# Causal masks of attention added in PSUM by VectorE

## The chip, the cores and the metric

The kernel runs on one core of a Trainium2 chip. A core has TensorE (PE in the profile; PEld is its weight load), VectorE (DVE), ScalarE (ACT), GpSimd (POOL) and SyncE (SP), which run their own instruction streams and meet at semaphores. The metric is the device time of one execution in microseconds. Before the change it is 2550.23 us, the median of 3 runs (2548.23 to 2552.7).

## The reference

One layer of a streaming trunk for 2048 prompt rows and 64 sample rows: adaLN-modulated RMSNorm, one input projection, a Mamba-2 branch beside a forgetting attention (FoX) branch, one output projection, a mixture of 16 experts, a final norm. Only the attention branch is touched:

```python
def one_block(args):                      # H = 8 heads, Dh = 64, blocks of 128 queries
    qi, Fi, pi = args
    s = jnp.einsum('bqhd,bkhd->bhqk', qi.astype(jnp.float32), kf) * scale
    s = s + (jnp.swapaxes(Fi, 1, 2)[..., :, None] - Fk_t[..., None, :])
    s = jnp.where(k_pos[None, None, None, :] <= pi[None, None, :, None], s, NEG_BIG)
    p = jax.nn.softmax(s, axis=-1)
    return jnp.einsum('bhqk,bkhd->bqhd', p, vf)
```

## The kernel before, in words

The stages follow one another: modulation, the SSD branch, the projection for q, k and v, attention, the output projection with the router, the experts, the final norm. `attention` (from L1203) is one block with a stream for each engine.

Each of the 8 heads has five chunks: four of four query tiles (128 queries each) of the prompt, chunk n with 4(n+1) key tiles, and one of a single tile, the sample's, with 5 key tiles. Everything is done twice, in two orientations.

- **Row maxima.** For each query tile the products q k are made with queries on the partitions, in *pieces* of up to 4 key tiles (`piece`, L1421), in one of two PSUM buffers `c_pm`. VectorE takes the maximum of a piece (`reduce`, L1549 or L1551), combines the pieces of a tile (L1555), and when a chunk's tiles are all done makes a diagonal matrix of the negated maxima (L1563, `c_dg`), which TensorE turns into a row (L1437) and VectorE copies into the operand `c_q` (L1578). Pieces run ahead of their use, by almost a chunk to more than one.
- **Scores.** An *item* is one key tile against the chunk's query tiles, keys on the partitions: two products, L1459 and L1465, into one of three PSUM buffers `c_ps`; the second brings the row of maxima in. ScalarE exponentiates it into one of 12 buffers `c_pr` (L1521). GpSimd adds the `c_pr` of a chunk up (L1396, L1399) for the softmax sums. TensorE multiplies by v (L1474), four items at a time, one step later; then come the copy and sum of the halves (L1529, L1586, L1587), the sums (L1481, L1534), the turn (L1488), and the division (L1593, L1597, `c_orow`).
- **Masks.** Where a tile of keys meets the tile of the same queries, the 128x128 block on the diagonal needs the causal mask. For a piece this is a third operand: a product of the identity with `neg_qk_r`, accumulated onto the piece (L1423). For an item it is a product with `neg_ts_r`, between the two score products (L1462). The last four items of each prompt chunk are such diagonal items, with 512, 384, 256 and 128 columns, and the first of the sample's. ScalarE makes the three rounded operands at the start of the stage (L1511 to L1513).

The order is written out by one generator, `program()`, that every engine walks: pieces are placed among the items by `PIECE_LEAD` and `PIECE_RATE`, four items form a step, and the products with v of a step come after the scores of the next. TensorE's score product of item i waits for the exponential of item i-3, and a piece waits for the reduction of the piece two before. Each engine takes its own part of this order strictly in turn.

Of the kernel before, what the change touches and what calls it, by code (L numbers as in the profile page):

```python
# [6 lines left out]
F32R = mybir.dt.float32r  # L7
I32 = mybir.dt.int32
U32 = mybir.dt.uint32
ACT = mybir.ActivationFunctionType  # L10
ALU = mybir.AluOpType
AX = mybir.AxisListType

P = 128
# [1188 lines left out]
def attention(nc, c, a, out_weights):  # L1203

    KR = HD + 2
# [3 lines left out]
    NPS = 3  # L1209
# [3 lines left out]
    units, pieces, items, rounds, steps = [], [], [], [], []  # L1213
    for h in range(H):
        for ch in chunks:
            ci = len(rounds)
            first_unit, first_piece, first_step, first_item = len(units), len(pieces), len(steps), len(items)
            for tile, k0, n, diag in ch:
                ps = range(len(pieces), len(pieces) + (n + 3) // 4)
                for x in ps:  # L1220
                    at = 4 * (x - ps[0])
                    pieces.append(dict(unit=len(units), slot=x - ps[0], at=at, nk=min(4, n - at), last=x == ps[-1]))
                units.append(dict(h=h, tile=tile, k0=k0, diag=diag, pieces=ps))
            nk = max(n for _, _, n, _ in ch)
            for kb in range(nk):
                j0 = next(j for j, (_, _, n, _) in enumerate(ch) if kb < n)
                diag = next((j for j, (_, _, _, d) in enumerate(ch) if d == kb), None)
# [60 lines left out]
    with ExitStack() as ctx:  # L1288
# [4 lines left out]
        km = sb("km", [KR, 2, TK], F32R)  # L1293
# [3 lines left out]
        dg = sb("dg", [P, 2, 4, P], F32R)  # L1297
        ident_r, ones_r = sb("ident_r", [P, P], F32R), sb("ones_r", [P, P], F32R)
        neg_qk_r, neg_ts_r = sb("neg_qk_r", [P, P], F32R), sb("neg_ts_r", [P, P], F32R)
        ot, odd, rinv, orow = sb("ot", [VW, 2, 512]), sb("odd", [HD, 2, 512]), sb("rinv", [P, 4, 1]), sb("orow", [P, 2, NT, HD])  # L1300
# [7 lines left out]
        stored = [sem("stored0"), sem("stored1")]  # L1308
        (pool_consts, dve_consts, masks_ready, m_done, mx_done, nm_ready, dg_ready, row_done, row_ready, s_done, exp_done, pv_done, acc_done,
         odd_out, ot_out, sums_done, sums_out, or_T, rinv_ready, o_ready) = map(sem, (  # L1310
            "pool_consts", "dve_consts", "masks_ready", "m_done", "mx_done", "nm_ready", "dg_ready", "row_done", "row_ready", "s_done",
            "exp_done", "pv_done", "acc_done", "odd_out", "ot_out", "sums_done", "sums_out", "or_T", "rinv_ready", "o_ready"))

        def wait(eng, s, n):

            if n >= 0:
                eng.wait_ge(s, n + 1)
# [3 lines left out]
        NARROW = 4 * P  # L1321

        last_item = [max(i for i, it in enumerate(items) if it["h"] == h) for h in range(H)]

# [77 lines left out]
        def _(pe):  # L1402
            started = set()

            def piece(x):
                pc = pieces[x]
                u = units[pc["unit"]]
                h, s, d, w = u["h"], u["h"] % 2, u["diag"] - pc["at"], pc["nk"]
                if (h, "max") not in started:
                    started.add((h, "max"))  # L1410
                    pe.wait_ge(narrow_max_loaded if h == 0 else max_loaded[s], 16 * N_MAX * (1 if h == 0 else h // 2 + 1))
                    if h == 1:
                        pe.wait_ge(pool_consts, 10)
                if h == 0 and u["tile"] >= 4 and "max rest" not in started:
                    started.add("max rest")
                    pe.wait_ge(max_loaded[0], 16 * N_MAX)
                    pe.wait_ge(pool_consts, 6)
                wait(pe, mx_done, x - 2)
                kc = slice(u["k0"] + pc["at"] * P, u["k0"] + (pc["at"] + w) * P)
                masked = 0 <= d < w  # L1420
                last = pe.matmul(p_m[x % 2][:, 0:w * P], q2[0:KR, s, u["tile"] * P:(u["tile"] + 1) * P], km[:, s, kc], start=True, stop=not masked)  # L1421
                if masked:
                    last = pe.matmul(p_m[x % 2][:, d * P:(d + 1) * P], ident_r[:], neg_qk_r[:], start=False, stop=True)  # L1423
                last.then_inc(m_done, 1)

# [13 lines left out]
            def scores(i):  # L1439
# [6 lines left out]
                h = it["h"]  # L1446
# [12 lines left out]
                pe.matmul(out[:, cols], k1[:, s, kc], q1[:, s, qc], start=True, stop=False)  # L1459
                if it["diag"] is not None:  # L1460
                    d = it["diag"]
                    pe.matmul(out[:, d * P:(d + 1) * P], ident_r[:], neg_ts_r[:], start=False, stop=False)  # L1462
                if it["kb"] == 0:
# [28 lines left out]
            pe.wait_ge(pool_consts, 2)  # L1492
            pe.wait_ge(masks_ready, 1)
            for what, n in program():
# [14 lines left out]
        def _(act):  # L1509
            load_functions(nc, act, LN_EXP)  # L1510
            act.activation(ident_r[:], c.ident[:], ACT.Copy)  # L1511
            act.activation(neg_ts_r[:], c.neg_ts[:], ACT.Copy)
            act.activation(neg_qk_r[:], c.neg_qk[:], ACT.Copy).then_inc(masks_ready, 1)  # L1513
            for what, n in program():
                if what == "scores":
                    it = items[n]
                    cols = columns(it)
                    wait(act, s_done, n)
                    wait(act, pv_done, n - RING)
# [17 lines left out]
        def _(dve):  # L1537
            def reduce(x):
# [6 lines left out]
                if j == 0 and pc["slot"] == 0:  # L1545
                    wait(dve, dg_ready, ci - 2)
                src = p_m[x % 2][:, 0:pc["nk"] * P]
                if many == 1:
# [22 lines left out]
            for what, n in program():  # L1571
                if what == "piece":
                    reduce(n)
                elif what == "row":
                    r = rounds[n]
                    w, q0 = r["n"] * P, r["tile0"] * P
                    wait(dve, row_done, n)
                    dve.tensor_copy(q2[ROW:ROW + 1, r["h"] % 2, q0:q0 + w], p_x[ROW:ROW + 1, 0:w]).then_inc(row_ready, 1)  # L1578
                elif what == "times_v" and items[n]["last"]:
                    ci = items[n]["chunk"]  # L1580
# [1150 lines left out]
```

## Time and profile before

| | |
|---|---|
| median of 3 runs | 2550.23 us |
| span of the profiled execution | 2549.3 us |
| TensorE busy in the span | 2275.2 us, 89% |
| VectorE busy | 1375.2 us, 54% |
| ScalarE busy | 980.2 us, 38% |
| GpSimd busy | 730.9 us, 29% |

The page's rows count an instruction as busy from its start to its end; a TensorE product's end is modelled, so successive products overlap in the rows, and the distance between starts tells the pace. "[0.25 <-DVE c_mx L1551]" behind a row says that the engine sat idle 0.25 us before it and what released it. A row with x3 stands for three instructions one after the other, with the time from the start of the first to the end of the last.

### The profile page before, as it was taken

How to read it: one execution, taken by the hardware profiler on the slowest of the kernel's cores; microseconds unless marked ns; L12 is line 12 of the kernel's file. 1: busy time of each engine (PE TensorE's matmuls, PEld its weight loads, DVE VectorE, ACT ScalarE, POOL GpSimd, SP SyncE). 2: the span in 40 equal slices, each digit the busy share in tenths (PEclk: the TensorE clock that was granted, in tenths of full speed). 3: DMA queues.
4: the chain of work that ended last, by engine and by line, in shares of the span. 5: the costliest groups of instructions: out<-in, count | busy, mean ns of one | idle time of the engine just before them, and what ended most of it. 6: DMA issues, size and time to landing. Idle time of an engine off the chain costs nothing. (4 is left out here: it accounts for less than half of the span.)

```text
span 2549.3 us, 35256 instructions
## 1 busy us (share of the span) xinstructions
PE 2275.2 (89%) x11464; PEld 1762.1 (69%) x11465; DVE 1375.2 (54%) x2803; ACT 980.2 (38%) x1730; POOL 730.9 (29%) x754
## 2 busy tenths in 40 slices
PE   4999999689999699999996999849999999999970
PEld 2899998467778556656654877638888888888850
DVE  2688888620110366666654677642355562435667
ACT  2566665311111135555555433222133451223443
POOL 0001110000000357777774012121323342223330
PEclk8999999799999689999997999869999999999995
DMA  6422221477763645555503644253567884557867
GB/s 224 176 78 87 74 79 55 161 238 251 261 211 112 150 105 106 107 108 105 104 16 125 198 150 133 96 209 96 177 196 241 283 286 118 150 139 237 278 209 280
DMA packets 191554, 408.40 MB, mean 160 GB/s; under 512 B 66490, under 2 KB 73960, under 8 KB 188032
## 3 DMA queue, kind: packets, MB, share of 16 engines
q1 hardware_dynamic: 153968, 272.98, 34.1%
q0 software_dynamic: 26704, 93.99, 13.5%
q10 hardware_dynamic: 10784, 40.18, 4.3%
q8 instruction: 54, 0.88, 0.1%
q14 instruction: 44, 0.36, 0.0%
HBM read 296.57 MB, written 110.53 MB: 160 GB/s over the span
## 5 line engine op out<-in xcount | busy, mean ns | idle before, releaser
L1399 POOL TENSOR_TENSOR c_acc<-c_acc,c_pr 128x512 f32<-128x512 f32 (+3 forms) x320 | 340.0, 1062 | 75.8 <-ACT c_pr L1521 35.0
L1521 ACT ACTIVATE c_pr<-c_ps,neg_f 128x512 f32<-128x512 f32 (+2 forms) x360 | 207.7, 594 | 162.9 <-PE c_ps L1465 157.7
L1551 DVE TENSOR_REDUCE c_mx<-c_pm 128x1 f32<-128x512 f32 (+3 forms) x304 | 178.8, 613 | 58.6 <-PE c_pm L1421 40.1
L256 PE MATMUL p_zx<-wa_hi,ah_hi 128*128 128x432 f32 x408 | 155.3, 381 | 11.4 <-DVE wa_lo L251 6.2
L1421 PE MATMUL c_pm<-c_km,c_q 66*128 66x512 f32 (+1 forms) x336 | 145.1, 448 | 22.0 <-DMA c_km<-f_k 16.2
L1474 PE MATMUL c_po<-c_pr,c_vv 128*64 128x512 f32 (+3 forms) x720 | 151.5, 523 | 0.0
L256 PE MATMUL x_pd<-x_d_hi,x_m_hi 128*128 128x512 f32 x344 | 141.1, 410 | 11.4 <-DVE x_m_lo L2513 11.4
L257 PE MATMUL p_zx<-wa_lo,ah_hi 128*128 128x432 f32 x408 | 149.7, 367 | 0.0
L258 PE MATMUL p_zx<-wa_hi,ah_lo 128*128 128x432 f32 x408 | 149.0, 365 | 0.0
L2426 ACT ACTIVATE x_sg<-x_pg 128x512 f32<-128x512 f32 x42 | 25.1, 597 | 318.7 <-PE x_pg L258 253.8
L628 POOL TENSOR_TENSOR yskip<-xs,params 128x512 f32<-128x512 f32 x17 | 25.9, 1522 | 419.0 <-ACT xs L557 419.0
L1459 PE MATMUL c_ps<-c_q,c_k 128*128 128x512 f32 (+2 forms) x360 | 136.7, 381 | 2.9 <-DMA c_vv<-in_cache_v_dram 2.9
L257 PE MATMUL x_pd<-x_d_lo,x_m_hi 128*128 128x512 f32 x344 | 137.5, 400 | 0.0
L258 PE MATMUL x_pd<-x_d_hi,x_m_lo 128*128 128x512 f32 x344 | 137.2, 399 | 0.0
L1465 PE MATMUL c_ps<-c_q,c_k 97*128 97x512 f32 (+2 forms) x360 | 136.3, 380 | 0.5 <-DVE c_q L1578 0.5
L256 PE MATMUL x_pu<-x_u_hi,x_x_hi 128*128 128x512 f32 x336 | 136.7, 407 | 0.0
L2301 POOL DMA_INDIRECT x<-x_out,x_dst x43 | 81.3, 1892 | 186.5 <-DVE x_out L2521 181.4
L256 PE MATMUL x_pg<-x_g_hi,x_x_hi 128*128 128x512 f32 x336 | 134.1, 399 | 0.8 <-DVE x_x_lo L2503 0.8
L258 PE MATMUL x_pg<-x_g_hi,x_x_lo 128*128 128x512 f32 x336 | 133.9, 398 | 0.0
L257 PE MATMUL x_pg<-x_g_lo,x_x_hi 128*128 128x512 f32 x336 | 133.8, 398 | 0.0
L1184 DVE SCALAR_TENSOR_TENSOR b_lo<-b_pu,b_hi 128x512 fp32r<-128x512 f32 (+1 forms) x40 | 24.4, 611 | 201.7 <-ACT b_hi L1123 201.7
L257 PE MATMUL x_pu<-x_u_lo,x_x_hi 128*128 128x512 f32 x336 | 133.1, 396 | 0.0
(394 smaller groups left out, 5704.2 us busy)
## 6 DMA issues: line engine op xcount, KB each, us to landing
x_raw_g<-in_w_gate_dram SPq DMA_DIRECT2D x32, 1024.0 KB, 7.4
x_raw_u<-in_w_up_dram SPq DMA_DIRECT2D x32, 1024.0 KB, 8.3
x_raw_d<-in_w_down_dram ACTq DMA_DIRECT2D x30, 1024.0 KB, 8.7
b_wa<-in_w_ada_dram POOLq DMA_DIRECT2D x16, 1024.0 KB, 6.9
c_k<-k_hi SPq DMA_DIRECT2D x14, 672.0 KB, 13.5
h_hi<-ah_hi SPq DMA_DIRECT2D x17, 512.0 KB, 2.6
h_lo<-ah_lo SPq DMA_DIRECT2D x17, 512.0 KB, 3.5
d_mix<-mix SPq DMA_DIRECT2D x17, 512.0 KB
```

The costliest lines, as they stand in the source:

```text
L256: pe.matmul(out, a_hi, b_hi, start=start, stop=False)
L257: pe.matmul(out, a_hi, b_lo, start=False, stop=False)
L258: return pe.matmul(out, a_lo, b_hi, start=False, stop=stop)
L628: pool.tensor_tensor(heads(yskip[:]), heads(xs[:]), wide(c.params[:, 3 * H:4 * H]), ALU.mult).then_inc(skip_ready, 1)
L1399: pool.tensor_tensor(acc[:, ci % 2, cols], acc[:, ci % 2, cols], pr[:, i % RING, cols], ALU.add).then_inc(acc_done, 1)
L1421: last = pe.matmul(p_m[x % 2][:, 0:w * P], q2[0:KR, s, u["tile"] * P:(u["tile"] + 1) * P], km[:, s, kc], start=True, stop=not masked)
L1459: pe.matmul(out[:, cols], k1[:, s, kc], q1[:, s, qc], start=True, stop=False)
L1465: pe.matmul(out[:, cols], k2[0:ROW + 1, s, kc], q2[0:ROW + 1, s, qc], start=False, stop=True).then_inc(s_done, 1)
L1474: pe.matmul(p_o[ci % 2][half * HD:(half + 1) * HD, cols], vv[:, it["h"] % 2, it["key"], :], pr[:, i % RING, cols], start=it["kb"] < 2, sto ...
L1521: act.activation(pr[:, n % RING, cols], p_s[n % NPS][:, cols], ACT.Exp, bias=c.neg_f[:, it["h"], it["key"]:it["key"] + 1]).then_inc(exp_do ...
L1551: dve.tensor_reduce(mx[:, u % 2, pc["slot"]:pc["slot"] + 1], src, AX.X, ALU.max).then_inc(mx_done, 1)
L2301: nc.gpsimd.indirect_dma_start(out=c.x2, out_offset=bass.IndirectOffsetOnAxis(ap=dst[:, 0:1], axis=0), in_=out[:], in_offset=None, compute ...
```

## The change

The two products with the identity are left out, with the operands made for them. VectorE adds the mask to the block in PSUM instead: for a piece just before its reduction, with a wait for that addition's own end in between; for a diagonal item at its place in the common order, as soon as the scores are done. ScalarE waits for that addition where it waited for the scores.

```diff
-                masked = 0 <= d < w
-                last = pe.matmul(p_m[x % 2][:, 0:w * P], q2[...], km[:, s, kc], start=True, stop=not masked)
-                if masked:
-                    last = pe.matmul(p_m[x % 2][:, d * P:(d + 1) * P], ident_r[:], neg_qk_r[:], start=False, stop=True)
-                last.then_inc(m_done, 1)
+                pe.matmul(p_m[x % 2][:, 0:w * P], q2[...], km[:, s, kc], start=True, stop=True).then_inc(m_done, 1)
...
-                if it["diag"] is not None:
-                    d = it["diag"]
-                    pe.matmul(out[:, d * P:(d + 1) * P], ident_r[:], neg_ts_r[:], start=False, stop=False)
...
-            pe.wait_ge(masks_ready, 1)
...
-            act.activation(ident_r[:], c.ident[:], ACT.Copy)
-            act.activation(neg_ts_r[:], c.neg_ts[:], ACT.Copy)
-            act.activation(neg_qk_r[:], c.neg_qk[:], ACT.Copy).then_inc(masks_ready, 1)
...
-                    wait(act, s_done, n)
+                    if it["diag"] is None:
+                        wait(act, s_done, n)
+                    else:
+                        act.wait_ge(scores_masked, masked_items.index(n) + 1)
...
+                if x in masked_pieces:                      # in VectorE's reduce(x), after its wait for m_done
+                    d = units[u]["diag"] - pc["at"]
+                    block = p_m[x % 2][:, d * P:(d + 1) * P]
+                    dve.tensor_tensor(block, block, c.neg_qk[:], ALU.add).then_inc(piece_masked, 1)
+                    dve.wait_ge(piece_masked, masked_pieces.index(x) + 1)
...
+                elif what == "scores" and items[n]["diag"] is not None:    # in VectorE's loop over program()
+                    d = items[n]["diag"]
+                    block = p_s[n % NPS][:, d * P:(d + 1) * P]
+                    wait(dve, s_done, n)
+                    dve.tensor_tensor(block, block, c.neg_ts[:], ALU.add).then_inc(scores_masked, 1)
```

## Rows read from the trace of the kernel before

**Rows 1.** The page's first part: busy us, share of the span, instructions.

```profile
PE 2275.2 (89%) x11464; PEld 1762.1 (69%) x11465; DVE 1375.2 (54%) x2803; ACT 980.2 (38%) x1730; POOL 730.9 (29%) x754
```

**Rows 2.** Stretches: length, busy us of PE, PEld, DVE, ACT, POOL, clock, DMA.

```profile
904.00:1345.00 441.00, 427.43 (x2117) 261.84 (x2117) 286.34 (x590) 231.63 (x407) 332.10 (x329) 0.99 0.42 89
1132.26:1191.23 58.97, 57.32 (x290) 35.32 (x288) 40.00 (x81) 31.29 (x56) 45.16 (x46) 1.00 0.47 97
1191.23:1250.20 58.97, 57.32 (x289) 35.34 (x288) 39.19 (x81) 31.25 (x56) 45.35 (x46) 1.00 0.48 98
```

**Rows 3.** Timeline of TensorE, an unmasked item: start us, us, instruction.

```profile
1137.38 0.40 PE L1459 MATMUL c_ps<-c_q,c_k 128*128 128x512 f32 x1
1137.61 0.40 PE L1465 MATMUL c_ps<-c_q,c_k 97*128 97x512 f32 x1
1137.85 0.40 PE L1421 MATMUL c_pm<-c_km,c_q 66*128 66x512 f32 x1
```

**Rows 4.** Waits from 900 to 1340: us in total, times, longest.

```profile
PEld c_pm L1421 <- DVE c_mx L1551: 29.5, 77, 1.7
```

**Rows 5.** Groups of instructions from 640 to 1420: the products with masks.

```profile
L1423 PE MATMUL c_pm<-c_neg_qk_r,c_ident_r 128*128 128x128 f32 x136 | 33.8, 248 | 0.0
L1462 PE MATMUL c_ps<-c_neg_ts_r,c_ident_r 128*128 128x128 f32 x136 | 33.0, 243 | 0.0
```

**Rows 6.** Timeline of TensorE, diagonal step of chunk 0.

```profile
1132.26 0.40 PE L1459 MATMUL c_ps<-c_q,c_k 128*128 128x512 f32 x1
1132.49 0.22 PE L1462 MATMUL c_ps<-c_neg_ts_r,c_ident_r 128*128 128x128 f32 x1
1132.55 0.45 PE L1465 MATMUL c_ps<-c_q,c_k 97*128 97x512 f32 x1
1132.83 0.40 PE L1421 MATMUL c_pm<-c_km,c_q 66*128 66x512 f32 x1
...
1134.03 0.50 PE L1421 MATMUL c_pm<-c_km,c_q 66*128 66x512 f32 x1
1134.37 0.23 PE L1459 MATMUL c_ps<-c_q,c_k 128*128 128x128 f32 x1
```

**Rows 7.** Timeline of TensorE behind a masked piece.

```profile
1111.31 0.22 PE L1423 MATMUL c_pm<-c_neg_qk_r,c_ident_r 128*128 128x128 f32 x1
1111.37 0.45 PE L1459 MATMUL c_ps<-c_q,c_k 128*128 128x512 f32 x1
1111.65 0.40 PE L1465 MATMUL c_ps<-c_q,c_k 97*128 97x512 f32 x1
```

**Rows 8.** Groups of VectorE by form: busy us, mean ns.

```profile
L690 DVE SCALAR_TENSOR_TENSOR seg<-p_h,e_in,neg_ts 128x128 f32<-128x128 f32 x136 | 36.4, 330 | 0.5 <-PE p_h L441 0.5
L1551 DVE TENSOR_REDUCE c_mx<-c_pm 128x1 f32<-128x128 f32 x32 | 9.2, 287 | 10.5 <-PE c_pm L1423 10.5
L1587 DVE TENSOR_TENSOR c_ot<-c_po,c_odd 64x128 f32<-64x128 f32 x8 | 2.3, 282 | 4.9 <-ACT c_odd L1529 4.9
```

**Rows 9.** Timeline of VectorE: reductions in diagonal steps of chunks 0, 1 and 3.

```profile
1133.30 1.96 DVE L1551 TENSOR_REDUCE c_mx<-c_pm 128x1 f32<-128x512 f32 x3
...
1143.24 1.97 DVE L1551 TENSOR_REDUCE c_mx<-c_pm 128x1 f32<-128x512 f32 x3
...
1183.58 1.15 DVE L1551 TENSOR_REDUCE c_mx<-c_pm 128x1 f32<-128x512 f32 x2
```

**Rows 10.** Timeline of VectorE, second step of chunk 3.

```profile
1171.41 0.54 DVE L1551 TENSOR_REDUCE c_mx<-c_pm 128x1 f32<-128x384 f32 x1
1171.98 0.15 DVE L1555 TENSOR_REDUCE c_nm<-c_mx 128x1 fp32r<-128x2 f32 x1
1172.06 1.28 DVE L1551 TENSOR_REDUCE c_mx<-c_pm 128x1 f32<-128x512 f32 x2
```

**Rows 11.** Timeline of ScalarE, diagonal step of chunk 0.

```profile
1133.03 1.64 ACT L1521 ACTIVATE c_pr<-c_ps,neg_f 128x512 f32<-128x512 f32 x3 [0.37 <-PE c_ps L1465]
```

**Rows 12.** Timeline of TensorE, second step of chunk 3.

```profile
1172.00 0.50 PE L1421 MATMUL c_pm<-c_km,c_q 66*128 66x512 f32 x1 [0.25 <-DVE c_mx L1551]
```

**Rows 13.** Timeline of GpSimd in the last head.

```profile
1328.71 14.31 POOL L1399 TENSOR_TENSOR c_acc<-c_acc,c_pr 128x512 f32<-128x512 f32 x11
```

More of the change, by code:

```diff
@@ L1297, in attention @@
         dg = sb("dg", [P, 2, 4, P], F32R)
-        ident_r, ones_r = sb("ident_r", [P, P], F32R), sb("ones_r", [P, P], F32R)
-        neg_qk_r, neg_ts_r = sb("neg_qk_r", [P, P], F32R), sb("neg_ts_r", [P, P], F32R)
+        ones_r = sb("ones_r", [P, P], F32R)
         ot, odd, rinv, orow = sb("ot", [VW, 2, 512]), sb("odd", [HD, 2, 512]), sb("rinv", [P, 4, 1]), sb("orow", [P, 2, NT, HD])
@@ L1308, in attention @@
         stored = [sem("stored0"), sem("stored1")]
-        (pool_consts, dve_consts, masks_ready, m_done, mx_done, nm_ready, dg_ready, row_done, row_ready, s_done, exp_done, pv_done, acc_done,
+        (pool_consts, dve_consts, piece_masked, scores_masked, m_done, mx_done, nm_ready, dg_ready, row_done, row_ready, s_done, exp_done, pv_done, acc_done,
          odd_out, ot_out, sums_done, sums_out, or_T, rinv_ready, o_ready) = map(sem, (
-            "pool_consts", "dve_consts", "masks_ready", "m_done", "mx_done", "nm_ready", "dg_ready", "row_done", "row_ready", "s_done",
+            "pool_consts", "dve_consts", "piece_masked", "scores_masked", "m_done", "mx_done", "nm_ready", "dg_ready", "row_done", "row_ready", "s_done",
             "exp_done", "pv_done", "acc_done", "odd_out", "ot_out", "sums_done", "sums_out", "or_T", "rinv_ready", "o_ready"))
@@ L1321, in attention @@
         NARROW = 4 * P
+        masked_items = [i for i, it in enumerate(items) if it["diag"] is not None]
+        masked_pieces = [x for x, pc in enumerate(pieces) if 0 <= units[pc["unit"]]["diag"] - pc["at"] < pc["nk"]]
         last_item = [max(i for i, it in enumerate(items) if it["h"] == h) for h in range(H)]
@@ L1407, in piece @@
                 u = units[pc["unit"]]
-                h, s, d, w = u["h"], u["h"] % 2, u["diag"] - pc["at"], pc["nk"]
+                h, s, w = u["h"], u["h"] % 2, pc["nk"]
                 if (h, "max") not in started:
@@ L1419, in piece @@
                 kc = slice(u["k0"] + pc["at"] * P, u["k0"] + (pc["at"] + w) * P)
-                masked = 0 <= d < w
-                last = pe.matmul(p_m[x % 2][:, 0:w * P], q2[0:KR, s, u["tile"] * P:(u["tile"] + 1) * P], km[:, s, kc], start=True, stop=not masked)
-                if masked:
-                    last = pe.matmul(p_m[x % 2][:, d * P:(d + 1) * P], ident_r[:], neg_qk_r[:], start=False, stop=True)
-                last.then_inc(m_done, 1)
+                pe.matmul(p_m[x % 2][:, 0:w * P], q2[0:KR, s, u["tile"] * P:(u["tile"] + 1) * P], km[:, s, kc], start=True, stop=True).then_inc(m_done, 1)
             emptied = [None, -1]
```

## The prediction

> **What bounds the kernel now.** I read the busy times first: TensorE is busy 89% of the span, VectorE 54% [rows 1]. That is a mean over stages, and only attention is touched, so the table by stretches comes next. There TensorE is busy 427 of 441 us at a granted clock of 0.99, GpSimd 332 and VectorE 286; one head in steady state takes 58.97 us and looks like the next one [rows 2]. A busy TensorE is not a full one, though: the ends of products are modelled. So I read the starts in the timeline. Where nothing waits, a 512-wide product starts 0.23 us after the one before it [rows 3], but again and again the starts are further apart, and the waits name one cause above others: the product that fills a maxima buffer waits 29.5 us, 77 times, for VectorE's reduction of the buffer two pieces back [rows 4]. The reader is to see two engines coupled through small rings (two buffers c_pm, three c_ps), each now ahead, now behind. What TensorE saves counts only where it is behind; what VectorE gets counts only where TensorE waits for it.
>
> **What goes.** 136 products for the maxima and 136 for the scores [rows 5]: 17 and 17 per head. Their busy means of 248 and 243 ns are latencies. Their price is the distance between starts. An unmasked item goes 0.23 + 0.24 [rows 3]; the masked one of the same width goes 0.23 + 0.06 + 0.28, to the next start [rows 6], so 0.10 more. After a masked piece, 0.06 for the product and 0.28 instead of 0.23 for the next [rows 7]: 0.11. I take 0.11 for all 34, which is 3.8 us a head and 30 us in eight heads, were TensorE alone the limit. The Trainium skill (TensorE: Matmul & The Clock Gate, "Wait — 56ns, not 53.3ns?") gives 55.6 ns from start to start for 128 columns; by it alone the products would be worth 15 us. The rows show the 0.06 and, behind it, another 0.05 on the following product. The three ScalarE copies that made the masks TensorE could read, and the wait for them, go too; attention's first product was not the last to be held by them (the loads are), so nothing.
>
> **What comes, and its price.** 272 VectorE additions of 128x128, one input and the output in PSUM. No VectorE operation of the kernel writes PSUM in that way, so bounds: from below, 0.28 us (an addition with one PSUM input and 128 columns, 282 ns; a reduction over 128 columns of PSUM, 287) less the 0.08 by which instructions that wait for nothing overlap; from above 0.33, the mean of an operation that reads 128x128 from PSUM, the same table `neg_ts` and a scalar [rows 8]; and since a write to PSUM is not seen, as far as 0.42, if the 128 columns had to pass once more ((0.69 - 0.29) x 128 / 384 = 0.13, from the reductions of 512 and 128 columns). I take 0.28, nearest in kind. Between instructions: three reductions of 0.69 end after 1.96 instead of 2.07 [rows 9], so a score's mask put into a full queue costs 0.20. A piece's mask is followed by a wait for its own end, and the small reduction that waits for its predecessor starts 0.03 after it (0.54 from 1171.41, next at 1171.98 [rows 10]); so 0.31. The skill (VectorE: DVE Perf Modes, "The DRAIN you can't avoid") says that a semaphore between chained operations costs nothing extra; by that the piece's mask would cost 0.20, and all 136 together 15 us less of VectorE's time, some 0.3 us a head on the path. The rows differ, and I go by them. In all, 17 x 0.20 + 17 x 0.31 = 8.7 us a head; VectorE goes from 40 busy in 59 to 49. It fits, on average. The waits decide.
>
> **A new wait.** The exponential of a diagonal item waited for TensorE; now for TensorE and then for VectorE, in order behind the reductions queued there, sometimes behind the assembly of the output. Behind the exponential waits the score product three items on, since there are three c_ps buffers.
>
> I went through one head from 1132.26 on, row after row: a step is four items of scores, with the pieces between them, then the products with v of the step before.
> - *Diagonal step of chunk 0.* VectorE is on the output of the chunk before and starts three reductions at 1133.30 [rows 9], each 0.67 on. The first item's scores were exponentiated from 1133.03, 0.69 each [rows 11]. Now its mask comes behind the first reduction, to 1134.18, the exponential ends at 1134.91, and the fourth item, which starts at 1134.37 [rows 6], starts at 1134.96. That piece ahead of it waited for VectorE already (1134.03), so earlier savings are lost. With 0.05 saved at the item itself: **+0.53**.
> - *Diagonal step of chunk 1*, ten us later, has the same order: three reductions from 1143.24, 1.97 us [rows 9], with rinv and orow in front. The fourth item is held in the same way: **+0.52**.
> - *Diagonal step of chunk 2.* VectorE has no backlog. Seven products less save 0.8, but the fourth item now waits for the first one's exponential: **-0.35** only.
> - *Diagonal step of chunk 3.* The reductions start behind orow, at 1183.58 [rows 9]; the first item's mask ends 0.88 after that, its exponential 0.73 later, so the fourth item starts at about 1185.24 instead of 1185.02. Of the 0.3 that three products less would have given by there nothing is left, and 0.05 is saved at the item itself: **+0.17**.
> - *Second step of chunk 3.* VectorE comes from c_ot; the 384-wide masked reduction (1171.41), one of 512 and a masked one of 512 follow without a pause, and the piece at 1172.00 waits for the first of them [rows 10, 12]. Two masks of 0.31 lie in this chain before the last piece of the step can start, less what the ready time and an existing gap give: **+0.43**.
> - *The other six steps* have a slack of 0.2 to 3 us at the buffers and a masked piece or two each: 0.10 to 0.14 stays of each, less where the next piece waits anyway (once 0.2 lost): -0.24, -0.31, -0.06, -0.09, -0.23, -0.22 (with the sample step), **-1.15** together.
>
> Sum of a head: 0.53 + 0.52 - 0.35 + 0.17 + 0.43 - 1.15 = +0.15 us of 58.97. Seven such periods: +1. In the first head the clock is partly the lower level and loads hold it, and VectorE sets the rate of the early pieces; a coarse count of the same kind gives between -0.5 and +2. In the second half of the last head there are no pieces, and GpSimd's sums run without a break, 11 in 14.3 us [rows 13]; the exponentials wait for them, so neither saving nor mask counts. Nothing outside attention changes. Forecast +1.5 us: the profiled span was 2549.3, the median of the three runs stands 0.9 over it, so 2550.2 + 1.5 = **2551.7**.
>
> **Rivals.**
> - *R1, slower: VectorE's queue becomes the bound.* If an addition in PSUM takes 0.42, or each wait for an exponential after it costs 0.15 more than I gave, every place above loses: the diagonal steps of chunks 0, 1 and 3 lose 0.14 each, chunk 2's 0.3, the second step of chunk 3 0.4 (two masks and a score's), and the pieces with 0.2 of slack 0.3: 1.4 us a head, 11 in all, 2563. It decides from about 0.34 us per addition on, where those 1.4 us come to half and the 0.2% is passed. For it: 77 waits for VectorE already [rows 4]; in order queues behind the output's assembly. Against: 19 us of 59 idle on VectorE.
> - *R2, faster: most of the saving lands.* If the additions cost 0.20 to 0.25 in effect, or the queue is freer when the diagonal items come (an orow or c_ot earlier as TensorE runs ahead), the two stalls of 0.5 shrink to 0.2 and the chain of chunk 3 to 0.1: -0.8 to -1.5 us a head, 6 to 12 us, so about 2542. For it: TensorE's share [rows 2]. Against: the reductions' start in rows 9 is set by ScalarE's copy of the last products, thus by TensorE itself; being earlier moves both.
> - *R3, the clock.* With fewer products TensorE could lose the granted 1.00 that it has in the steady heads [rows 2]; one head at the lower of its two levels would add tens of us. No stretch of a steady head shows a fall though TensorE waits in it, so 2%.
>
> **The numbers.** Within 0.2% (about 5 us, what a measurement of this kernel can tell): mine, 46%. Slower by more: R1 with its milder forms, 29%, R3 with 2%: 31%. Faster: R2, 23%. Mine alone would be 2547 to 2556. For 8 in 10 I reach to most of R2 and R1: 2540 to 2566.
>
> **What would show it.** In the profile after: the addition at 0.28 us, VectorE's busy time up by about 75 us; no L1423 or L1462 products; the head at 58.97 +- 0.5; the score products of the fourth item of each of the first two diagonal steps waiting for ScalarE (few such waits now), 0.5 us each; the waits of c_pm's products for VectorE up from 29.5 us to some 35 to 40. Wrong if the addition is 0.4 or more, if the head moves over 1 us, or if the clock of the steady heads falls.

## The result, and the profile after

The changed kernel takes 2570.89 us (median of 6 runs, 2567.15 to 2575.27) where the kernel before takes 2552.33 in the same comparison (6 runs, 2548.23 to 2559.41): 1.0076 of it, 95% interval 1.0065 to 1.0087. The forecast was 2551.7 in a range of 2540 to 2566: no change forecast, 0.76% slower measured, outside the range.

The profiled span is 2572.2 us against 2549.3. Attention, from the first product of a piece to the start of the last `orow`, takes 532.9 instead of 511.8 us. The other 1.8 us lie outside it, where the code is the same and the profiles of the other kernels below (but for the one without masks) spread over 11 us. First the page's busy line, which answers to [rows 1]:

```profile
PE 2270.7 (88%) x11192; PEld 1729.8 (67%) x11193; DVE 1441.1 (56%) x3075; ACT 978.6 (38%) x1727; POOL 724.7 (28%) x754
```

TensorE is busy 4.5 us less in all, VectorE 66 more. By stretches, as in [rows 2] (length; busy us of PE, PEld, DVE, ACT, POOL; granted clock; DMA): attention, then heads 3, 4 and 5 (counted from 0), then three pieces of head 4:

```profile
904.00:1345.00 441.00, 405.77 (x1784) 224.87 (x1784) 336.23 (x814) 217.15 (x385) 308.52 (x313) 0.97 0.41 86
...
1079.16:1142.88 63.72, 58.75 (x255) 32.70 (x254) 47.58 (x116) 31.16 (x56) 44.31 (x45) 0.95 0.44 90
1142.88:1206.20 63.32, 58.96 (x256) 32.86 (x254) 48.12 (x116) 31.07 (x56) 44.54 (x45) 0.95 0.44 90
1206.20:1267.28 61.08, 56.08 (x255) 31.05 (x254) 47.46 (x116) 31.09 (x56) 44.37 (x45) 1.00 0.46 94
1171.00:1178.00 7.00, 5.19 (x27) 3.03 (x26) 5.75 (x15) 2.55 (x5) 4.94 (x6) 1.00 0.00 0
1178.00:1185.00 7.00, 6.97 (x21) 3.90 (x20) 3.24 (x9) 3.00 (x5) 4.58 (x5) 0.58 0.01 2
1185.00:1192.00 7.00, 6.87 (x25) 3.21 (x23) 6.50 (x12) 2.98 (x5) 4.74 (x4) 0.93 0.00 0
```

Two losses can be read here. A head at full clock takes 61.0 to 61.1 us instead of 58.97: TensorE's busy time fell by 1.2 us, but its idle time rose from 1.65 to 5.0. And two of the heads, 3 and 4, are longer still, 63.7 and 63.3, at a mean clock of 0.95. The last three lines show where: in the first of them TensorE is busy 5.19 of 7 us, the next one has a clock of 0.58 (between the levels of 1.2 and 2.4 GHz), then it comes back. Before, none of the heads after the first had such a stretch. The first head has one such stretch more too; it grew from 88.05 to 92.13.

The additions (groups: instructions; busy us, mean ns) took what was expected of them, 0.29 us:

```profile
L1543 DVE TENSOR_TENSOR c_pm<-c_pm,neg_qk 128x128 f32<-128x128 f32 x136 | 39.9, 293 | 27.0 <-PE c_pm L1421 26.1
L1581 DVE TENSOR_TENSOR c_ps<-c_ps,neg_ts 128x128 f32<-128x128 f32 x136 | 36.8, 290 | 19.1 <-PE c_ps L1459 16.9
```

The waits from 900 to 1360 (us in total, times, longest). The first line answers to [rows 4]: 29.5 us and 77 times before. The second is new; the third was 1.3 us (5 times) and the last 8.3 us (longest 0.8) before:

```profile
PEld c_pm L1421 <- DVE c_mx L1549: 52.2, 124, 1.7
...
ACT c_pr L1514 <- DVE c_ps L1581: 81.8, 63, 3.1
...
PEld c_ps L1456 <- ACT c_pr L1514: 24.0, 36, 0.8
...
PE c_px L1434 <- DVE c_orow L1600: 12.8, 14, 1.4
```

The diagonal step of chunk 0 in head 5, the timelines of VectorE, ScalarE and TensorE (start us, us, instruction, wait in brackets); it answers to [rows 6, 9, 11], 74 us later:

```profile
1207.25 0.67 DVE L1549 TENSOR_REDUCE c_mx<-c_pm 128x1 f32<-128x512 f32 x1
1207.85 0.28 DVE L1581 TENSOR_TENSOR c_ps<-c_ps,neg_ts 128x128 f32<-128x128 f32 x1
1208.05 0.67 DVE L1549 TENSOR_REDUCE c_mx<-c_pm 128x1 f32<-128x512 f32 x1
...
1211.24 0.30 DVE L1543 TENSOR_TENSOR c_pm<-c_pm,neg_qk 128x128 f32<-128x128 f32 x1 [0.31 <-PE c_pm L1421]
1211.58 0.29 DVE L1549 TENSOR_REDUCE c_mx<-c_pm 128x1 f32<-128x128 f32 x1
...
1208.16 2.16 ACT L1514 ACTIVATE c_pr<-c_ps,neg_f 128x512 f32<-128x512 f32 x4 [1.55 <-DVE c_ps L1581]
...
1207.98 0.49 PE L1421 MATMUL c_pm<-c_km,c_q 66*128 66x512 f32 x1 [0.32 <-DVE c_mx L1549]
1208.90 0.33 PE L1456 MATMUL c_ps<-c_q,c_k 128*128 128x128 f32 x1 [0.43 <-ACT c_pr L1514]
```

It is the forecast stall: the first item's mask stands behind a reduction (1207.25), its exponential starts at 1208.16, and the fourth item, 2.11 us behind the head's start before, comes at 2.70. The price of a mask in the queue is the distance 1207.85 to 1208.05, 0.20; of a piece's mask, whose own end is waited for, 1211.24 to 1211.58, 0.34.

The step that the forecast had most wrong is the diagonal one of chunk 2. VectorE then also reduces the pieces of the next head's chunk 0 and makes their diagonal matrix (`c_dg`). In the kernel before, in the head that starts at 1191.23, the step starts at 1218.27 (VectorE, then TensorE):

```profile
1221.10 0.69 DVE L1563 TENSOR_TENSOR c_dg<-ident,c_nm 128x512 fp32r<-128x512 f32 x1 [0.22 <-DVEq L1558]
1223.12 0.18 DVE L1593 RECIPROCAL c_rinv<-c_px 128x4 f32<-128x4 f32 x1 [1.33 <-PE c_px L1488]
...
1220.38 0.23 PE L1459 MATMUL c_ps<-c_q,c_k 128*128 128x128 f32 x1
...
1222.62 0.46 PE L1488 MATMUL c_px<-ident,c_ot 66*128 66x66 f32 x4
1223.91 0.30 PE L1437 MATMUL c_px<-c_dg,c_ones_r 128*128 128x128 f32 x1 [0.83 <-DVE c_orow L1597]
```

And in the changed kernel, in the head that starts at 1206.20, the step starts at 1234.19 (VectorE, TensorE, then GpSimd):

```profile
1237.07 0.69 DVE L1547 TENSOR_REDUCE c_nm<-c_pm 128x1 fp32r<-128x512 f32 x1
1237.98 1.38 DVE L1561 TENSOR_TENSOR c_dg<-ident,c_nm 128x512 fp32r<-128x512 f32 x1 [0.22 <-DVEq L1556]
1239.29 0.48 DVE L1581 TENSOR_TENSOR c_ps<-c_ps,neg_ts 128x128 f32<-128x128 f32 x2
1239.68 0.17 DVE L1596 RECIPROCAL c_rinv<-c_px 128x4 f32<-128x4 f32 x1
1239.88 0.43 DVE L1600 TENSOR_TENSOR c_orow<-c_px,c_rinv 128x256 f32<-128x256 f32 x1
...
1236.37 0.33 PE L1456 MATMUL c_ps<-c_q,c_k 128*128 128x128 f32 x1 [0.42 <-ACT c_pr L1514]
...
1238.61 0.46 PE L1482 MATMUL c_px<-ident,c_ot 66*128 66x66 f32 x4
1240.46 0.30 PE L1434 MATMUL c_px<-c_dg,c_ones_r 128*128 128x128 f32 x1 [1.38 <-DVE c_orow L1600]
...
1236.40 2.42 POOL L1400 TENSOR_TENSOR c_acc<-c_acc,c_pr 128x512 f32<-128x512 f32 x2 [0.27 <-ACT c_pr L1514]
```

Before, the reciprocal waited for TensorE: VectorE had 1.33 us to spare. Now three pieces' masks and two scores' masks are done ahead of the diagonal matrix, and two more scores' masks behind it, and the reciprocal starts 1.07 us after the turned products instead of 0.50. The row product of the sample's chunk stands behind `orow` on TensorE, because both use `c_px`; it waits 1.38 us instead of 0.83.

The step thus loses in two places. Its fourth item starts 2.18 us into it, where it was 2.11 before and the forecast had it 0.35 earlier: the first item's exponential waits for its mask, and that stands behind the mask and the reduction of a piece. The rest, 0.55 us, comes at the row.

A third term lies in that second loss. The diagonal matrix takes 1.38 us here and 0.69 in the row of the kernel before. It begins at 1237.98, while the second of GpSimd's two additions is running (1237.81 to 1238.82), and ends 0.54 us behind it. This holds throughout: in the fifteen kernels of this document, each of the 126 full diagonal matrices that began while no such addition was running took 0.69 us, and of the 354 that began while one was running all but 5 ended 0.54 to 0.69 us behind its end. An estimate from the rows: had it taken 0.69 us, the reciprocal would have been free to start at 1238.99, ahead of 1239.11, where TensorE's turned products allow it. With the masks alone the row would not have been late.

### The profile page after: what moved, and what is told of

Its sections match the earlier page's. It is cut to its first block and busy times, and to the rows that moved or that the text cites. A ratio compares the mean times of both kernels' runs of the same rounds, so it can differ in the third digit from the quotient of the medians.

```text
span 2572.2 us, 34980 instructions
## 1 busy us (share of the span) xinstructions
PE 2270.7 (88%) x11192; PEld 1729.8 (67%) x11193; DVE 1441.1 (56%) x3075; ACT 978.6 (38%) x1727; POOL 724.7 (28%) x754
## 3 DMA queue, kind: packets, MB, share of 16 engines
q1 hardware_dynamic: 153968, 272.98, 33.8%
q0 software_dynamic: 26704, 93.99, 13.5%
## 5 line engine op out<-in xcount | busy, mean ns | idle before, releaser
L1400 POOL TENSOR_TENSOR c_acc<-c_acc,c_pr 128x512 f32<-128x512 f32 (+3 forms) x320 | 333.7, 1043 | 102.9 <-ACT c_pr L1514 64.9
L1549 DVE TENSOR_REDUCE c_mx<-c_pm 128x1 f32<-128x512 f32 (+3 forms) x304 | 184.0, 613 | 16.8 <-PE c_pm L1421 12.2
L1421 PE MATMUL c_pm<-c_km,c_q 66*128 66x512 f32 (+1 forms) x336 | 153.7, 472 | 29.7 <-DMA c_km<-f_k 15.8
```

The costliest lines, as they stand in the source:

```text
L1400: pool.tensor_tensor(acc[:, ci % 2, cols], acc[:, ci % 2, cols], pr[:, i % RING, cols], ALU.add).then_inc(acc_done, 1)
L1549: dve.tensor_reduce(mx[:, u % 2, pc["slot"]:pc["slot"] + 1], src, AX.X, ALU.max).then_inc(mx_done, 1)
```

## The experiments

The heads are compared by their period, between the first score products of two heads, at full clock: 58.97 before, 61.05 after. Ratios are to the kernel before, with their 95% intervals; three to five rounds each. The cuts of code show the lines that matter, against the changed kernel; in "Products doubled" and "Products and additions both" they are against the kernel before. The expectations speak of theories: the waits that the additions bring (A, with A2 for chunk 2's diagonal step), the work alone, the clock.

**Neither products nor additions.** All causal masks of attention are left out.

```diff
-        masked_items = [i for i, it in enumerate(items) if it["diag"] is not None]
+        masked_items = [i for i, it in enumerate(items) if it["diag"] is not None and (False)]
...
-        masked_pieces = [x for x, pc in enumerate(pieces) if 0 <= units[pc["unit"]]["diag"] - pc["at"] < pc["nk"]]
+        masked_pieces = [x for x, pc in enumerate(pieces) if 0 <= units[pc["unit"]]["diag"] - pc["at"] < pc["nk"] and (False)]
```

> Leaves both causal masks out of the computation: neither products nor additions. It shows what the 272 products are worth and what the additions then take back. Theory A (the products are worth 0.11 us each, but only where TensorE is the later engine): 2 to 3 us a head, 15 to 24 us faster than the kernel before, so the additions cost some 35 to 45 us against this kernel. Rival (VectorE's reductions set the pace of attention anyway): under 8 us faster, since its work here is that of before.

2498.09 us, 0.9786 (0.9771 to 0.9801), but that isn't the price of the masks: without them the router gives the experts other rows, and some 30 us less lie behind attention. Only the heads count:

```profile
1177.39:1234.19 56.80, 54.00 (x255) 31.32 (x254) 38.98 (x82) 30.55 (x56) 44.90 (x46) 1.00 0.49 102
```

2.17 us less for 34 products: 0.064 each, not 0.11. It is also about what could be gained by hiding the masks in this order of work. Against it the additions as built cost 61.05 - 56.80 = 4.25 a head.

**One half of the change each.** In the first the scores' masks are added by VectorE and the pieces' stay products, in the second the other way round.

```diff
@@ scores_dve @@
+                if masked:
+                    last = pe.matmul(p_m[x % 2][:, d * P:(d + 1) * P], ident_r[:], neg_qk_r[:], start=False, stop=True)
@@ pieces_dve @@
+                    pe.matmul(out[:, d * P:(d + 1) * P], ident_r[:], neg_ts_r[:], start=False, stop=False)
```

> Only the scores' masks are added by VectorE; those of the pieces stay products. Theory A (the loss comes from exponentials that wait in VectorE's queue, with three buffers behind them): the two stalls of 0.5 us and the late one of chunk 2 are all here, less 17 products of 0.11: +1 to +1.5 us a head, 8 to 14 us slower than before. Rival B (VectorE's added work ahead of the reductions is what costs): half or less of the 19 us of the whole change, since a score's mask takes 0.2 of the 0.53 us of each pair: 2 to 6 us slower.

> Only the pieces' masks are added by VectorE; those of the scores stay products. Theory A (exponentials in the queue): 0 to 5 us slower than before. Rival B (work ahead of the reductions): 10 to 16 us slower, most of the 19 us. If both single changes together give much less than 19 us, the two act on each other: a full queue makes the wait long.

2561.01 us, 1.0037 (1.0024 to 1.0051), and 2554.08, 1.0011 (1.0002 to 1.002). A head of each:

```profile
1193.79:1253.82 60.03, 56.65 (x272) 33.47 (x271) 42.99 (x98) 31.16 (x56) 45.10 (x46) 1.00 0.46 95
```

```profile
1190.38:1249.44 59.06, 56.57 (x273) 32.97 (x272) 43.44 (x99) 31.13 (x56) 44.33 (x46) 1.00 0.47 97
```

The scores' masks cost 1.1 us a head, the pieces' 0.05, together 2.08. So 0.9 come only when both are there. Most of it is in chunk 2's diagonal step, which is 0.26 us shorter than before with the scores' masks alone, 0.31 shorter with the pieces' alone, and 0.63 longer with both. Neither half has a stretch at the lower clock in its steady heads.

**Products doubled.** Each mask product is made twice on TensorE (the masked entries only become twice as negative).

```diff
+                    pe.matmul(p_m[x % 2][:, d * P:(d + 1) * P], ident_r[:], neg_qk_r[:], start=False, stop=False)
```

> The kernel before with each mask product made twice, 272 more of 128 columns on TensorE, nothing else. What a product is worth where it is added: at 0.06 us from start to start (weights loaded beside the one before) 12 to 16 us slower if TensorE is the bound nearly everywhere, 5 to 10 if half of it is hidden in TensorE's waits; at 0.11 each, 20 to 30 us.

2569.57 us, 1.0073 (1.0057 to 1.0088); a head takes 61.75, +2.78 for 34 products: 0.082 each. With the 0.064 for taking one away, TensorE's share of the price is 0.06 to 0.08. That the rest of a saving is waited away at the next buffer is argued from the waits, not shown by itself.

**VectorE's work without the wait.** The masks stay products; where a score's mask would be added, VectorE reduces a 128x128 table in SBUF (277 ns, 136 times), after waiting for the same score product, and ScalarE doesn't wait for it.

```diff
-                    dve.tensor_tensor(block, block, c.neg_ts[:], ALU.add).then_inc(scores_masked, 1)
+                    dve.tensor_reduce(load_only[:, masked_items.index(n):masked_items.index(n) + 1], c.neg_ts[:], AX.X, ALU.max).then_inc(scores_masked, 1)
-                        act.wait_ge(scores_masked, masked_items.index(n) + 1)
+                        wait(act, s_done, n)
```

> The kernel before with all its mask products; beside them VectorE makes, at the place of each score's mask, a reduction of 128 columns that nobody waits for. It puts the additions' load into VectorE's queue without the exponential's wait. The head took 58.97 us before and 60.07 with the scores' masks on VectorE, which has 17 products less. Theory A (the wait of the exponential, with three buffers behind it, costs): 59.0 to 59.5 us a head, under 5 us slower than before. Rival B (the load itself, ahead of the reductions): 60 us a head or more, 8 to 16 us slower.

2549.38 us, 0.9996 (0.9982 to 1.001). A head:

```profile
1127.54:1186.48 58.94, 57.24 (x289) 35.33 (x288) 42.35 (x98) 31.30 (x56) 45.43 (x46) 1.00 0.47 97
```

VectorE's extra work is free in these places of its queue. So what costs 1.1 us a head in `scores_dve` (more, as it saves 17 products) is ScalarE standing in line behind VectorE. This run leaves out the write to PSUM as well as the wait; the change of order below, which keeps both and returns 0.8 of the 1.1 us, speaks for the wait.

**Chunk 2's scores back to products.** The changed kernel, but the diagonal items of chunk 2 are masked by TensorE.

```diff
-        masked_items = [i for i, it in enumerate(items) if it["diag"] is not None]
+        masked_items = [i for i, it in enumerate(items) if it["diag"] is not None and (it["chunk"] % 5 != 2)]
...
+                if it["diag"] is not None and (it["chunk"] % 5 == 2):
+                    d = it["diag"]
+                    pe.matmul(out[:, d * P:(d + 1) * P], ident_r[:], neg_ts_r[:], start=False, stop=False)
```

> The changed kernel with the scores' masks of chunk 2's diagonal step (4 of 17 in a head) made by products again. In the changed kernel this step lost 0.55 us where the prediction had it save 0.35, and the row of maxima behind it waited for the output's division, behind dg and two masks on VectorE. Theory A2 (the queue of masks, dg and division in this one step is what makes both halves of the change together cost 1.0 us a head more than their sum): 60.0 to 60.3 us a head instead of 61.0 to 61.1, 6 to 9 us faster than the changed kernel, 10 to 13 slower than before. Rival (the surplus is spread over all steps): 60.8 or more.

2564.33 us, 1.0041 (1.0024 to 1.0058). VectorE, TensorE and GpSimd in that step of head 3, which starts at 1077.40; the step starts at 1105.37:

```profile
1108.77 0.69 DVE L1574 TENSOR_TENSOR c_dg<-ident,c_nm 128x512 fp32r<-128x512 f32 x1 [0.22 <-DVEq L1569]
1109.92 0.18 DVE L1609 RECIPROCAL c_rinv<-c_px 128x4 f32<-128x4 f32 x1 [0.46 <-PE c_px L1491]
...
1110.71 0.30 PE L1440 MATMUL c_px<-c_dg,c_ones_r 128*128 128x128 f32 x1 [0.82 <-DVE c_orow L1613]
...
1107.45 3.73 POOL L1401 TENSOR_TENSOR c_acc<-c_acc,c_pr 128x512 f32<-128x512 f32 x3
```

The reciprocal waits for TensorE again, the row product for 0.82, and at that row the head is 0.62 us behind the kernel before instead of 1.57. The period falls from 61.05 to 60.10: four masks per head, out of 34, cost 0.95 of the 2.08. Of this, 0.38 are at the fourth item, which starts 1.80 us into the step instead of 2.18, and 0.56 at the row. The second part has two causes that this run takes away together: the two masks behind the diagonal matrix, and GpSimd, whose addition starts at 1108.87, 0.10 us after the diagonal matrix, so that this takes 0.69 us again. `chosen`, below, has the long diagonal matrix (1.37 us, from the same point of the step) with no mask behind it, and there the row waits 0.95 us, 0.12 more than before. So the rest of the 0.56 needs both together, by these rows and the estimate above; no run has the masks with a short diagonal matrix.

**Products and additions both.** The changed kernel, and TensorE makes its products as well, with tables of zeros.

```diff
-            act.activation(neg_ts_r[:], c.neg_ts[:], ACT.Copy)
+            act.activation(neg_ts_r[:], c.zeros[:], ACT.Copy)
-            act.activation(neg_qk_r[:], c.neg_qk[:], ACT.Copy).then_inc(masks_ready, 1)
+            act.activation(neg_qk_r[:], c.zeros[:], ACT.Copy).then_inc(masks_ready, 1)
```

> The changed kernel, and beside it TensorE still makes all 272 products, with a table of zeros: VectorE's work and waits of the change without its saving. The clock theory (fewer products let the granted clock fall: three stretches of 6.8 us at the lower level that the kernel before doesn't have): no more such stretches than before, heads 3 and 4 like the others, so 7 us come back, against up to 17 to 20 us for the products: 5 to 13 us slower than the changed kernel. If TensorE waits for VectorE wherever the change lost time, the products are hidden: under 1 us a head over 61.0. If the low stretches stay, it is TensorE's waiting and not the number of products that brings them.

2582.91 us, 1.0115 (1.0094 to 1.0136). One head with and one without a stretch at the lower clock:

```profile
1093.17:1158.28 65.11, 61.93 (x290) 36.96 (x288) 47.31 (x115) 31.21 (x56) 44.58 (x46) 0.95 0.43 88
1158.28:1220.62 62.34, 59.04 (x290) 35.11 (x288) 47.01 (x115) 31.20 (x56) 44.54 (x46) 1.00 0.44 92
```

At full clock 1.3 us over the changed kernel, 0.038 for each product: next to the waits of the additions, a product costs less than the 0.064 that it was worth without them. And three heads have the lower clock although no product is missing. So it isn't the missing products that bring it, as my rival R3 had it and the expectation too; the waiting is what both kernels share.

**VectorE takes a score's mask before the reduction queued ahead of it.** In VectorE's stream alone, a piece's reduction and the diagonal item right behind it change places; first for the changed kernel, then with the scores' masks alone.

```diff
-            for what, n in program():
+            for what, n in masks_first():
...
+                    if held is not None and what == "scores" and n in masked_items:
+                        yield what, n
+                        yield held
```

> The changed kernel with one thing in another order: on VectorE the mask of a diagonal item stands before the reduction of the piece that the common order puts right ahead of that item. The work is the same. Theory A (the loss is the exponential's wait behind reductions that stand before its mask, with three buffers): the stalls of 0.6 us in the diagonal steps of chunks 0 and 1 go, chunk 2's shrinks since its third mask no longer stands behind the diagonal product; 59.3 to 60.2 us a head instead of 61.05, 7 to 14 us faster than the changed kernel, 6 to 12 slower than before. Rival (reductions put 0.2 to 0.3 later give it back, since the pieces wait for them in the same steps): 60.7 or more.

> Only the scores' masks on VectorE (60.07 us a head), each before the reduction ahead of it. Theory A: the stalls of 0.58 and 0.58 and most of chunk 3's 0.3 go, the products saved stay: 58.5 to 59 us a head, 0 to 4 us faster than before. Rival: 59.5 or more.

The stalls of the fourth items in chunks 0 and 1 go: the one in chunk 0 starts 0.19 us later than in the kernel before instead of 0.59, and by the one in chunk 1 the head is 0.05 us behind instead of 0.95. VectorE and TensorE in head 6, from 1264.94:

```profile
1265.98 0.28 DVE L1599 TENSOR_TENSOR c_ps<-c_ps,neg_ts 128x128 f32<-128x128 f32 x1
1266.18 0.67 DVE L1549 TENSOR_REDUCE c_mx<-c_pm 128x1 f32<-128x512 f32 x1
...
1267.24 0.22 PE L1456 MATMUL c_ps<-c_q,c_k 128*128 128x128 f32 x1
```

A head at full clock falls to 60.17, and with the scores' masks alone to 59.25, from 60.05. Chunk 2's diagonal step gains nothing, although that was expected: it takes 6.80 us instead of 6.69, because the diagonal matrix starts 0.67 us later in it. The times: 2552.8 us, 1.001 (1.000 to 1.002), for the scores alone, where it was 1.0037. For both, 2571.41, 1.0089 (1.0072 to 1.0106), no better than the changed kernel, where 7 to 14 us less were expected; four of its six steady heads have a stretch at the lower clock:

```profile
1202.15:1264.94 62.79, 57.80 (x256) 32.80 (x255) 46.75 (x116) 31.40 (x56) 44.80 (x46) 0.95 0.44 92
1264.94:1325.11 60.17, 55.16 (x256) 30.98 (x255) 46.58 (x116) 31.30 (x56) 44.83 (x46) 1.00 0.46 93
```

**Six products as a filler.** In every such stretch of a steady head, in all these kernels, the clock falls 33.8 to 36.4 us into the head, 0.4 to 2.0 us after the row product for which TensorE waited at the end of chunk 2. So TensorE gets six products of 512 columns there, into the maxima buffer that the next piece overwrites; they compute nothing that is used.

```diff
+                    if n % NC_H == NC_H - 1:
+                        fill(n)
...
+                    wait(pe, mx_done, x - 2)
+                    for _ in range(6):
+                        pe.matmul(p_m[x % 2][:], ones_r[:], k1[:, rounds[n]["h"] % 2, 0:512], start=True, stop=True)
```

> The changed kernel; TensorE makes six products of 512 columns more in each head, just where it waits for the sample chunk's row of maxima behind the division, into a maxima buffer that is empty then (the next piece overwrites them). The clock theory: the stretches at the lower level in heads 1 to 6, all begun 34 to 36 us into a head, just behind this wait, are gone, every head takes 61.0 to 61.6, and the kernel is 3 to 8 us faster than the changed one, 12 to 16 slower than before. Rival (those stretches have another cause, or are rare in the timed runs): six products cost 0 to 0.3 us a head and the time is 2571 to 2573.

> The same six products, in the kernel with the masks before the reductions, whose heads took 60.17 us without and 61.2 to 62.9 with a stretch at the lower level, and which was as slow as the changed kernel (2571). The clock theory: 60.2 to 60.5 in every head; 2558 to 2562, 10 us less, so that the better order shows its worth of 0.9 us a head at last. Rival: 2570 to 2572.

TensorE in head 5 of the changed kernel with the filler, and that head:

```profile
1231.55 0.47 PE L1492 MATMUL c_px<-ident,c_ot 66*128 66x66 f32 x4
1231.83 1.65 PE L1444 MATMUL c_pm<-c_k,c_ones_r 128*128 128x512 f32 x6
1233.40 0.30 PE L1434 MATMUL c_px<-c_dg,c_ones_r 128*128 128x128 f32 x1
```

```profile
1199.16:1260.19 61.03, 57.42 (x261) 32.07 (x260) 47.44 (x116) 31.03 (x56) 44.34 (x45) 1.00 0.45 94
```

The filler lies in the wait and costs nothing: 61.03. All six steady heads are now 61.0 to 61.1, none at a lower clock, and the first is back from 92.13 to 89.62. Attention takes 525.3 us instead of 532.9, so in these two profiled executions 7.6 of the 21.1 us that it lost were the clock and 13.5 the waits. The times show less: 2565.53 us, 1.0066 (1.0053 to 1.0079), which is 15 us over the kernel before where the changed kernel was 18.6 over it. The intervals overlap, so for this pair the times don't settle the gain; 3 to 8 us were expected. For the pair with the masks first they do: 2563.51, 1.0052 (1.004 to 1.0064), against 1.0089 (1.0072 to 1.0106), heads 60.15 to 60.22 throughout, attention 519.0 instead of 528.7.

**Only the masks with room.** The scores' masks stay products, but for the sample's item. The pieces' masks go to VectorE where a step of `pieces_dve` had gained: tiles 1 to 3 of chunk 0's pieces, tiles 0 and 1 of chunks 2 and 3, from the second head on; 57 masks out of 272. Then the same set of pieces with all scores' masks on VectorE, taken first.

```diff
+        CHOSEN = ((3, 0), (3, 1), (0, 1), (0, 2), (0, 3), (2, 0), (2, 1))
+        masked_items = [i for i, it in enumerate(items) if it["diag"] is not None and (it["chunk"] % 5 == 4)]
```

> A mixture, from the second chunk group on: VectorE adds the mask only for the pieces of chunk 3's first two tiles, chunk 0's last three and chunk 2's first two, and for the sample's item; all other masks are products. These are the steps in which the kernel with the pieces' masks on VectorE gained against before (0.22, 0.38 and 0.12 us) and the places where it lost (0.58 in the second step of chunk 3, 0.11 each behind chunk 3's and the sample's pieces) are left out. If the steps act alone: 58.97 - 0.8 = 58.2 us a head, 5 to 7 us faster than before. If moving one step shifts the meeting of GpSimd and the diagonal product (0.69 to 1.57 us) elsewhere: 58.5 to 59, no difference that can be measured.

> The mixture's choice of pieces (58.41 us a head with the scores' masks as products but for the sample's), now with all scores' masks on VectorE, each before the reduction ahead of it. If both gains add: 58.0 to 58.4, 6 to 9 us faster than before. If VectorE's fuller queue in the diagonal step of chunk 2 (three pieces' masks, four scores' masks, the diagonal product) costs again what it did in the changed kernel: 58.8 to 59.3, no faster than before.

The first is faster than both kernels: 2545.47 us, 0.9972 (0.9962 to 0.9983). Its heads take 58.41, but one of them has a short stretch at the lower clock:

```profile
957.64:1016.05 58.41, 56.59 (x281) 34.44 (x280) 42.00 (x89) 31.09 (x56) 45.11 (x46) 1.00 0.49 100
1016.05:1075.61 59.56, 57.81 (x282) 35.23 (x280) 41.96 (x89) 31.09 (x56) 45.06 (x46) 0.97 0.47 96
```

The second is a miss: 2572.42 us, 1.0097 (1.0077 to 1.0116), heads of 59.8 to 60.1, and three of 62.6 to 62.9 with the lower clock. Chunk 2's diagonal step takes 6.9 to 7.3 us there instead of 5.88, with a wait of 1.6 to 1.9 us for the row: the scores' masks in it brought both losses back.

## Why the prediction was wrong

The forecast of a head was +0.15 us; it is +2.08 at full clock, and the clock comes on top. By steps, each from the start of its first item to that of the next step's, forecast and measured (head 5, timelines of both kernels):

```
step                 forecast  measured
diagonal, chunk 0     +0.53     +0.48
chunk 1, first        -0.24     -0.13
diagonal, chunk 1     +0.52     +0.53
chunk 2, first        -0.31     +0.02
chunk 2, second       -0.06     +0.05
diagonal, chunk 2     -0.35     +0.63
chunk 3, first        -0.09     -0.09
chunk 3, second       +0.43     +0.52
chunk 3, third        -0.23     +0.03
diagonal, chunk 3     +0.17     +0.19
sample                -0.22     -0.14
sum                   +0.15     +2.09
```

- **Right.** The addition (0.28 forecast, 0.290 and 0.293 measured), its price in the queue (0.20, with some luck: the row cited for it gives 0.22 or 0.23) and with its own wait (0.31; 0.34 in the lines above, 0.33 in the mean), and the four stalls that were found by following VectorE's queue, all within 0.1 us. The Trainium skill (VectorE: DVE Perf Modes, "The DRAIN you can't avoid") has a semaphore between chained operations cost nothing extra; here the distance between starts is 0.34 us with the wait and 0.20 without, so the measurement decides, as it did in the forecast.
- **The step that failed: "Diagonal step of chunk 2. VectorE has no backlog."** That was true of the kernel before, and the step was put at -0.35 where it came out at +0.63. This miss of 0.98 is half of the 1.94 us. About 0.42 of it is at the fourth item: the pieces' masks and reductions, with their waits, are themselves a backlog for the first item's mask (the fourth item starts 2.18 us into the step, 1.85 in `scores_dve`). The other 0.55 is at the row: VectorE does five masks more ahead of the diagonal matrix and two behind it, and what it then owes is the reciprocal and `orow`, behind which TensorE's row product stands. I followed each mask to the exponential and from there to the fourth item, and stopped; the second path, through `rinv` and `orow` to the row, I didn't walk, although "Seven products less save 0.8" made TensorE arrive there earlier. Nor did the forecast have the diagonal matrix's meeting with GpSimd, which doubled it to 1.38 us. `c2_scores_pe` returns 0.95.
- **A term mis-sized: what a removed product is worth.** Between two items without a wait it is the 0.11 that I took. Over a head it is 0.064 (`no_masks`), 0.082 for one added, 0.038 beside the additions. "0.10 to 0.14 stays of each" in the six other steps was too much: forecast -1.15 together, measured -0.26, which is 0.89 of the 1.94 us. The likely reason is that the piece's mask holds the `c_pm` buffer for longer than the product did, and the next piece waits what was saved: the wait for `c_mx` rose from 29.5 to 52.2 us, where I forecast 35 to 40.
- **The clock (R3, 2%).** It made 7.6 of the 21.1 us in the profiled execution; the times with the filler give it about half of that. I held against it that TensorE waits in the steady heads and no clock falls; that said nothing of a kernel whose TensorE is idle three times as long. Its form was wrong too: I thought of a whole head at the lower level, for tens of us; it is a short stretch that cost 2.3 to 2.7 us in the changed kernel, and only in some heads.
- **R1** had the right sign and nearly the size (2563), but its cause, an addition of 0.34 us or more, isn't there. It is the same queue with additions of 0.29. It should have been the place where a second waiter is looked for, not a variant of the price.

What stays open: what decides in which head the clock falls. It isn't the length of the one wait alone. `c2_scores_pe` waits 0.82 us there, like the kernel before, and has stretches in three heads; halves of the change with waits of 0.8 have none. The rows show only that it begins behind that wait, and that with work in the wait no steady head of the two kernels tried had one. Whether `chosen` would gain with the filler wasn't tried.

## What to carry to other kernels

When work moves to an engine with an in-order queue, its busy time is the wrong account: work of the same length cost nothing where nobody waited for it, and 1.1 us a head where ScalarE did. Follow every instruction behind the moved one to all its waiters, also those that had slack before, and move only what lies in a gap: 57 of 272 masks gained 0.3%, all of them lost 0.8%. A shifted queue also meets the other engines at other moments, as the diagonal matrix met GpSimd's addition here. A stage in which TensorE is nearly always busy also lives from its clock, so waits added there can cost twice; products without a use, laid in the longest wait, are a cheap test of that and took the stretches at the lower clock away.

## What the runs showed of the hardware

- In two of the six steady heads of the changed kernel the clock fell to the lower level behind a wait of TensorE of 1.4 us; with six products in that wait (1.65 us) it stayed at 1.00 in all six steady heads of two kernels. The Trainium skill (TensorE: Matmul & The Clock Gate, "A second HAM failure mode: psum-queue depth-cycling") describes short idles between groups of products that make the clock swing; the trace agrees in that the falls come behind such idles, but not every one brings a fall: all six heads have the wait of 1.4 us.
- An addition of 128x128 in place in PSUM takes 0.290 us, like a reduction that only reads as much (0.287), so the write back to PSUM costs nothing that shows.
- The diagonal matrix, a VectorE multiplication with both inputs in SBUF, took 0.69 us in this step in five of the six steady heads of the kernel before (1.53 in the other), 1.38 in every one of the changed kernel and 0.69 again in `c2_scores_pe`, the same operation on the same sizes. What decides is which engine started first: begun during one of GpSimd's additions (1.01 us long in the changed kernel), it ended about 0.55 us behind that addition's end; begun 0.05 to 0.14 us ahead of one, as in the kernel before and in `c2_scores_pe`, it took 0.69.
